# A three-layer transformer kernel on one core: reordered low parts, weight sums and turns

## What was changed

It moves instructions within the lists of ScalarE, VectorE and TensorE; none is added or left out. `x_sums` is issued in two halves with the low part of N1b between them. The first activations (`act_of(0)`) go ahead of P1's low part on VectorE, `gate_of(0)` ahead of the high part of the sums on ScalarE. `weight_sum("T4")` goes behind the low part of D0 (p = 0) and of Da (p = 3), and `result("C22", 0)` ahead of P4's low part. Turns for the next stage stand between the last products in two more stages and behind the attention's output product. Smaller moves touch the low part of the cumulated gate, the rounds for keys and values, the convolution's taps and the order of the output heads. The load queue's program is the same.

```diff
--- before.py
+++ after.py
@@ -1120,11 +1120,11 @@
 
                 weights("N1b")
                 block("P1", 0)
+                act.wait_ge(rstd, 2 * ST[stat] + 2)
+                gate_of(0, u0 + OP["N0b", 0], PAIR[0] if f else F0)
                 act.wait_ge(sx_ok, f + 1)
                 act.wait_ge(w_used, u0 + OP["N0b", 0] + 1)
                 act.activation(yhi[:, :, :], xsum, ACT.Copy).then_inc(sx_hi, 1)
-                act.wait_ge(rstd, 2 * ST[stat] + 2)
-                gate_of(0, u0 + OP["N0b", 0], PAIR[0] if f else F0)
                 block("P2", 0)
                 gate_of(1, u0 + OP["N1b", 0], GU)
                 act_out(0)
@@ -1574,10 +1574,10 @@
             split_at(6)
             head_scale(1, Z[:, :, 512:1024], FOX_H, FOX_DH)
             mem_round_lo(0)
-            split_at(7)
             dve.wait_ge(c_hi, 1)
             low = slice(64, CK)
             dve.tensor_tensor(cT[low, :], B[3][low, 0:S], cT[low, :].bitcast(F32), ALU.subtract).then_inc(c_out, 1)
+            split_at(7)
             evac(EV_IN + 2, 5, Z[:, 1, 1536:2048], PAIR[2], "h0")
             heads_out(HT_KF, KT[:, 2:4, :], G_KF)
             split_at(8)
@@ -1737,13 +1737,17 @@
                     .then_inc(dve_step, 1)
                 return steps[0]
 
-            def x_sums(total):
+            def x_sums(total, second):
 
                 dve.wait_ge(dve_step, total)
                 a11, a12 = xsum[:, 0:4, 0:P], xsum[:, 4:8, 0:P]
                 a21, a22 = xsum[:, 0:4, P:S], xsum[:, 4:8, P:S]
-                link(dve.tensor_tensor(a22, a21, a22, ALU.subtract))
-                dve.tensor_tensor(a21, a11, a21, ALU.subtract)
+                if not second:
+                    steps[0] += 1
+                    dve.tensor_tensor(a22, a21, a22, ALU.subtract).then_inc(dve_step, 1)
+                    dve.wait_ge(dve_step, steps[0])
+                    dve.tensor_tensor(a21, a11, a21, ALU.subtract)
+                    return
                 link(dve.tensor_tensor(a11, a22, a11, ALU.subtract))
                 dve.tensor_tensor(a12, a12, a11, ALU.add).then_inc(sx_ok, 1)
 
@@ -1814,11 +1818,12 @@
                     hi, lo = act_parts(d)
                     dve.tensor_tensor(lo[:, :], act_bank(d)[:, :], hi[:, :].bitcast(F32), ALU.subtract).then_inc(act_lo, 1)
 
-                x_sums(total)
+                x_sums(total, False)
                 weights("N1b")
-                block("P1", 0)
+                x_sums(total, True)
                 dve.wait_ge(rstd, 2 * ST[stat] + 2)
                 act_of(0, PAIR[0] if f else F0)
+                block("P1", 0)
                 dve.wait_ge(sx_hi, f + 1)
                 dve.tensor_tensor(ylo[:, :, :], xsum, yhi[:, :, :].bitcast(F32), ALU.subtract).then_inc(sx_lo, 1)
                 block("P2", 0)
@@ -1827,11 +1832,11 @@
                 block("P5", 0)
                 block("P6", 0)
                 block("P3", 0)
-                weight_sum("T4", f, 0)
                 block("P7", 0)
                 weights("D0")
+                weight_sum("T4", f, 0)
+                result("C22", 0)
                 block("P4", 0)
-                result("C22", 0)
                 weights("D1")
                 result("C12", 0)
                 weight_sum("T1", f, 1)
@@ -1844,12 +1849,12 @@
                     square_act(p - 1, 0)
                     square_act(p - 1, 1)
                     block("P6", p)
-                    if p not in ADDED_T4:
-                        weight_sum("T4", f, p)
                     block("P3", p)
                     block("P7", p)
                     act_out(2 * p)
                     weights("Da", p - 1)
+                    if p not in ADDED_T4:
+                        weight_sum("T4", f, p)
                     act_out(2 * p + 1)
                     block("P2", p)
                     result("C22", p)
@@ -1876,9 +1881,10 @@
                 act_out(FJ - 1)
                 if kv:
                     kv_round_lo(1)
+                if kv:
+                    kv_round_lo(2)
                 split_at(u0 + FFN_UNITS)
                 if kv:
-                    kv_round_lo(2)
                     kv_round_lo(3)
                 split_at(u0 + FFN_UNITS + 1)
 
@@ -1933,9 +1939,9 @@
             conv_gate(1)
             conv_evac(4)
             split_at(U_COUT, U_COUT + 1)
-            conv_taps(2)
             conv_lo(0)
             conv_lo(1)
+            conv_taps(2)
             conv_evac(5)
             conv_taps(3)
             conv_gate(2)
@@ -2058,8 +2064,8 @@
             combine(4)
             diff_max(11)
             o_sum(1)
+            o_norm(1)
             heads_lo(0)
-            o_norm(1)
             diff_max(12)
             evac(EV_V1, U_V1 + 1, VD[:, 1, HALF:D], PAIR[1], "h6")
             combine(5)
@@ -2547,11 +2553,11 @@
                                       not first)
                     ins.then_inc(w_used, 1)
 
-                def down_part(d, u, t, half):
+                def down_part(d, u, t, half, k0=0, k1=2):
 
                     hi, lo = act_parts(d)
                     slot = home(u)
-                    for k in range(2):
+                    for k in range(k0, k1):
                         c = slice(k * D + half * HALF, k * D + half * HALF + HALF)
                         x = slice((2 * k + t) * P, (2 * k + t) * P + P)
                         o = PAIR[half][t][:, :]
@@ -2632,22 +2638,35 @@
                 turn_act(FJ - 1, GROUPS - 1)
                 if kv:
                     kv_round(1)
-                down("Db", SQUARES - 1, (lambda: kv_round(2)) if kv else (lambda: None))
+                d, u = down_ready("Db", SQUARES - 1)
+                down_part(d, u, 0, 0)
+                down_part(d, u, 0, 1)
+                if kv:
+                    kv_round(2)
+                down_part(d, u, 1, 0)
+                d1, u1 = down_ready("DN2", 0)
+                down_part(d1, u1, 0, 0).then_inc(tok0_done, 1)
                 if kv:
                     kv_round(3)
-                d, u = down_ready("DN2", 0)
-                down_part(d, u, 0, 0).then_inc(tok0_done, 1)
-                down_part(d, u, 0, 1).then_inc(tok0_done, 1)
-                down_part(d, u, 1, 0).then_inc(tok1_half, 1)
-                if nxt:
+                down_part(d1, u1, 0, 1).then_inc(tok0_done, 1)
+                down_part(d, u, 1, 1).then_inc(w_used, 1)
+                down_part(d1, u1, 1, 0).then_inc(tok1_half, 1)
+                if f == 0:
                     for j in range(4):
                         turn(nxt, 0, j, h, h_waits(nxt))
-                down_part(d, u, 1, 1).then_inc(w_used, 1)
+                down_part(d1, u1, 1, 1, 0, 1)
+                if f and nxt:
+                    turn(nxt, 0, 0, h, h_waits(nxt))
+                    turn(nxt, 0, 1, h, h_waits(nxt))
+                down_part(d1, u1, 1, 1, 1, 2).then_inc(w_used, 1)
+                if f and nxt:
+                    turn(nxt, 0, 2, h, h_waits(nxt))
+                    turn(nxt, 0, 3, h, h_waits(nxt))
 
             ffn(0, "ffn0", h_waits("ffn0"), nxt="ffn1")
-            ffn(1, "ffn1", h_waits("ffn1"), turned=True)
-
-            first_group(U_CIN, "cin", PAIR[0], h, h_waits("cin"))
+            ffn(1, "ffn1", h_waits("ffn1"), turned=True, nxt="cin")
+
+            first_group(U_CIN, "cin", PAIR[0], h, h_waits("cin"), turned=True)
             def conv_feed(p, is_b):
 
                 if not is_b:
@@ -2696,9 +2715,9 @@
                 if k < 2:
                     conv_feed(k + 2, True)
             last_group(U_COUT + 2, PAIR[1], "ffn2")
-            ffn(2, "ffn2", h_waits("ffn2"), turned=True)
-
-            ffn(3, "ffn3", h_waits("ffn3"), kv=True)
+            ffn(2, "ffn2", h_waits("ffn2"), turned=True, nxt="ffn3")
+
+            ffn(3, "ffn3", h_waits("ffn3"), kv=True, turned=True)
 
             def q_round(j):
 
@@ -2866,18 +2885,24 @@
             pe.wait_ge(w_lo, U_O + 2)
             for k in (4, 5):
                 out_heads(1, k, 0)
+            out_heads(0, 4, 1)
             heads_pair(3)
-            for k in (4, 5):
+            out_heads(0, 5, 1)
+            out_heads(1, 4, 1)
+            pe.wait_ge(ao_lo, 4)
+            for half in range(2):
+                for k in (6, 7):
+                    out_heads(half, k, 0)
+            for k in (6, 7):
                 out_heads(0, k, 1)
-            pe.wait_ge(ao_lo, 4)
-            for t in range(TOKS):
-                for k in (6, 7):
-                    out_heads(0, k, t)
-            for k in (6, 7):
-                out_heads(1, k, 0)
-            for k in range(4, KD):
+            for k in (5, 6):
                 out_heads(1, k, 1)
-            ffn(4, "ffn4", h_waits("ffn4"))
+            for j in range(2):
+                turn("ffn4", 0, j, h, h_waits("ffn4"))
+            out_heads(1, 7, 1)
+            for j in range(2, 4):
+                turn("ffn4", 0, j, h, h_waits("ffn4"))
+            ffn(4, "ffn4", h_waits("ffn4"), turned=True)
 
 
```

## The program it belongs to

```python
def swiglu(x, w_gu, w_down):            # D = 1024, FF = 2816, x: 256 x 1024 after rmsnorm
    gate, up = jnp.split(x @ w_gu, 2, axis=-1)
    return (jax.nn.silu(gate) * up) @ w_down

# second block, each layer l:
if l == N_A_LAYERS:
    k, v = shared_kv(h, kv_norm_g, w_kv)
h = h + 0.5 * rmsnorm_2(swiglu(rmsnorm_2(h, g[0]), ffn_w_gu[l, 0], ffn_w_down[l, 0]), g[1])
xn = rmsnorm_2(h, g[2])
mix = short_gated_conv(...) if l < N_A_LAYERS else diff_attention(...)
h = h + rmsnorm_2(mix, g[3])
h = h + 0.5 * rmsnorm_2(swiglu(rmsnorm_2(h, g[4]), ffn_w_gu[l, 1], ffn_w_down[l, 1]), g[5])
```

## Where the time went without the edit

| | before |
|---|---|
| median of 3 runs | 1271.92 us |
| profiled execution, its own time | 1271.37 us |
| its span | 1269.6 us |
| TensorE matmul busy | 1253.5 us (99%) |
| TensorE weight load busy | 1028.9 us (81%) |
| VectorE busy | 1042.7 us (82%) |
| ScalarE busy | 804.0 us (63%) |
| granted TensorE clock | 0.999 |
| DMA | 277.32 MB, mean 218 GB/s |

### Its profile

How to read it: one execution, slowest core, us unless ns; L and a number is a source line. 1 busy time by engine, 2 the same in 40 slices (tenths; PEclk the granted TensorE clock), 3 DMA queues, 4 the chain that set the end, 5 groups by cost and what they waited for, 6 DMA issues and landing times.

```text
span 1269.6 us, 15538 instructions
## 1 busy us (share of the span) xinstructions
PE 1253.5 (99%) x5897; PEld 1028.9 (81%) x5897; DVE 1042.7 (82%) x1035; ACT 804.0 (63%) x986; POOL 192.4 (15%) x224
## 2 busy tenths in 40 slices
PE   9999999999999999999999999999999999999998
PEld 7888878888888878788778888788888877788886
DVE  6766689999799996767899997999977568999984
ACT  6674576665576664645766664766656466766662
POOL 6142130110001100102201101111001003301100
PEclk9999999999999999999999999999999999999999
DMA  9537498997649955568979978389745535999931
GB/s 333 174 100 231 133 313 254 268 270 248 201 151 255 269 168 180 188 226 215 320 249 245 271 251 255 116 237 274 219 166 173 184 125 168 315 286 262 266 135 44
DMA packets 143002, 277.32 MB, mean 218 GB/s; under 512 B 8992, under 2 KB 39896, under 8 KB 142928
## 3 DMA queue, kind: packets, MB, share of 16 engines
q1 hardware_dynamic: 120192, 229.67, 51.6%
q0 software_dynamic: 22288, 45.54, 19.7%
q10 hardware_dynamic: 448, 1.12, 0.2%
HBM read 275.24 MB, written 1.05 MB: 218 GB/s over the span
## 4 chain that ended last, share of the span: by engine, by line
PE 77%; DVE 12%; issue 4%; ACT 3%; DMA 3%; POOL 0%; DVEq 0%; SPq 0%; ACTq 0%
PE B L2102 14%; PE B L2104 14%; PE B L2103 14%; DVE w_lo L1359 7%; PE B L2558 6%; PE B L2560 6%; PE B L2559 6%; PE T L2102 3%; PE T L2104 3%; PE T L2103 3%; DMA VD<-in_ffn_w_gu 2%; DVE VD L1378 1%; DMA Z<-in_ffn_w_gu 1%; ACT w_hi L1082 1%; ACT w_hi L768 1%
## 5 line engine op out<-in xcount | busy, mean ns | idle before, releaser
L1359 DVE TENSOR_TENSOR w_lo<-w_raw,w_hi 128x2048 fp32r<-128x2048 f32 x129 | 296.5, 2299 | 87.5 <-ACT w_hi L768 87.2
L768 ACT ACTIVATE w_hi<-w_raw 128x2048 fp32r<-128x2048 f32 x129 | 247.1, 1918 | 102.7 <-PE B L2560 60.3
L2102 PE MATMUL B<-w_hi,xt_lo 128*128 128x512 f32 x652 | 260.5, 400 | 5.1 <-DVE w_lo L1359 2.1
L2104 PE MATMUL B<-w_hi,xt_hi 128*128 128x512 f32 x652 | 254.7, 391 | 0.0
L2103 PE MATMUL B<-w_lo,xt_hi 128*128 128x512 f32 x652 | 254.0, 390 | 0.0
L2558 PE MATMUL B<-w_hi,act_lo 128*128 128x512 f32 x440 | 172.5, 392 | 0.8 <-DVE w_lo L1359 0.4
L2560 PE MATMUL B<-w_hi,act_hi 128*128 128x512 f32 x440 | 171.4, 390 | 0.0
L2559 PE MATMUL B<-w_lo,act_hi 128*128 128x512 f32 x440 | 171.3, 389 | 0.0
L2102 PEld LDWEIGHTS B<-w_hi,xt_lo 128*128 128x128 f32 x652 | 122.4, 188 | 36.1 <-issue 6.2
L2104 PEld LDWEIGHTS B<-w_hi,xt_hi 128*128 128x128 f32 x652 | 122.4, 188 | 26.4
L2103 PEld LDWEIGHTS B<-w_lo,xt_hi 128*128 128x128 f32 x652 | 122.6, 188 | 23.3
(11 more groups left out here) (330 smaller groups left out, 2110.0 us busy)
## 6 DMA issues: line engine op xcount, KB each, us to landing
w_raw<-in_ffn_w_down SPq DMA_DIRECT2D x88, 512.0 KB, 5.8
Z<-in_ffn_w_gu SPq DMA_DIRECT2D x64, 512.0 KB, 8.1
w_raw<-in_ffn_w_gu SPq DMA_DIRECT2D x48, 512.0 KB, 5.2
nat<-in_ffn_w_gu SPq DMA_DIRECT2D x32, 512.0 KB, 7.8
QT<-in_ffn_w_gu SPq DMA_DIRECT2D x32, 512.0 KB, 7.0
Z<-in_ffn_w_gu POOLq DMA_DIRECT2D x32, 512.0 KB, 8.8
w_raw<-in_conv_w_in SPq DMA_DIRECT2D x24, 512.0 KB, 4.7
w_raw<-in_w_down SPq DMA_DIRECT2D x22, 512.0 KB, 6.6
```

The costliest lines, as they stand in the source:

```text
L768: act.activation(whi[home(u)][:, :], raw[slot][:, :], ACT.Copy).then_inc(w_hi, 1)
L1359: dve.tensor_tensor(wlo[home(u)][:, :], src, whi[home(u)][:, :].bitcast(F32), ALU.subtract).then_inc(w_lo, 1)
L2102: pe.matmul(bank[:, :], lo[:, k, x], whi[s][:, c], start=first, stop=False, skip_group_check=more)
L2104: return pe.matmul(bank[:, :], hi[:, k, x], whi[s][:, c], start=False, stop=last, skip_group_check=more)
```

## Measured

Change in run time: +1.7%.

The changed kernel takes 1293.49 us (median of 6 runs, 1292.43 to 1294.17) against 1271.74 us before (6 runs, 1270.97 to 1272.7): a ratio of 1.0171, 95% interval 1.0158 to 1.0184. It is 21.8 us slower.

A forecast was written before the change was run, and what follows sets the result against it. The prediction took TensorE, busy 1253.5 of 1269.6 us, as the bound, with new stalls paid almost in full: 1271.9 plus 17 us for the late T4 minus 6 us of gains gives 1283 us, range 1275 to 1289.

The forecast's parts named there:

- a late T4 reaches D1: VectorE, all five gated blocks: T4 behind D0 delays P4, D1's low part and T1; D1's first product comes 3.2 us later.
- The size of that delay: D1 in each of five blocks: 3.2 us from late T1, up to 1 us from B12's load; taken as 3.4, together 17 us.
- the sum "1271.9 + 17 - 6": Whole kernel: starting time plus 17 us for late T4 in five blocks, minus 6 us of gains, giving 1283 us.
- The other moves: N1b between halves of x's sums 2.3 us; turns between last products 0.9 and 2.2; keys, convolution, heads 1.5; together 6 us.
- The rival way: Late T1 does not reach D1, only the gains are left: 1266 us; faster by over 0.2% was given 0.10.

## Review

### Why the time came out above the forecast

The main cause of the measured 21.8 us is the sum T4 of the first square, moved on VectorE from ahead of P7's low part to behind D0's. With T4 put back, and the short result C22 behind it, the kernel takes 1264.19 us in place of 1293.49 us; with these two moves alone added to the kernel before, it takes 1299.31 us in place of 1271.33 us. They cost 28 to 29 us, and the rest of the change gives back 7. With C22 left where the change has it and T4 one place earlier, ahead of D0's low part, 22.4 of the 29.3 us are gone, so the cost is T4's in the main and not C22's.

The forecast was 1283 us, with 1275 to 1289 us as the range; the measured 1293.5 us lies above it. Point by point:

- That a late T4 reaches D1 through P4's high part, P4's low part, D1's low part and T1, and delays it in each of five stages: right. That T1, put at 213.8 us, started at 213.79 is partly luck. The chain on VectorE ran 0.9 us ahead of the forecast and had ended by 212.9 us; then T1 waited 0.91 us for the load of B12, which the forecast had put at 214.9 us. D1's first product was put at 216.9 us or up to a microsecond later, and it started at 216.83.
- The size of that delay, 3.4 us in each stage and 17 us in all: nearly right. The five waits of D1 hold 18.2 us, and P4 ahead of it waits 2.4 us in all where P7 waited 1.2 us before. With the clock kept full, as told in the next point, the late T4 still cost 1284.70 - 1264.19 = 20.5 us, 4.1 us a stage, so this term was 3.5 us too small.
- The step that failed is the sum "1271.9 + 17 - 6": it charged each stall with its own length and nothing else, as if the products behind it ran as before. In the trace TensorE sits idle for 3.5 to 3.7 us ahead of D1, and around D1 the granted clock falls from 2.4 to 1.2 GHz, for 3.4 us in three of the stages and for 6.8 us in the other two, with matmuls 0.43 us apart in place of 0.23 us. The mean clock of the whole span falls to 0.990. With TensorE kept busy through the wait by repeated products, D1 starting at the same time, the clock stayed at 1.0 and the kernel took 1284.70 us: the slow clock alone costs 8.8 us, a term that the sum left out. Without it the kernel would have been where the forecast had it, within 2 us.
- The other moves, taken as 6 us of gain: right, 7.1 us with T4 put back (1264.19 us against 1271.33 us before). The low part of N1b between the halves of the sums of x was to remove stalls on the weights' low parts, and turns between last products those on the turned input's low part; both, 3.0 and 0.9 us, are gone from TensorE's waits. How the 7.1 us divide among the moves was not measured.
- The rival way, that the late T1 does not reach D1 and the time is 1266 us: it did not happen. With T4 back it is 1264.2 us.

The Trainium skill's page "TensorE: Matmul & The Clock Gate", under Terms, puts the penalty of a reduced clock at the time spent in it times the share of pulses left out. The mean clock of 0.990 over 1291.8 us means some 13 us of clock lost by that rule (an estimate; 1 us of it is there before as well, at 0.999). The run with the gap filled gave 8.8 us, so the measurement stays below the rule here.

Under the stall lies a more general cause. VectorE is nowhere near full over the span (81%), but in the first stage it worked before without a gap of more than 0.2 us from P3's low part to T1. In the new order it starts four pieces of work before their inputs are there: P7's low part waits 1.31 us for ScalarE, D0's 0.43 us, P4's 1.39 us (its high part cannot be written before T4 is), and T1 waits 0.91 us for the load of B12, which stands in the queue behind the one that waits for T4. That is 4.0 us; in all five stages it comes to 20.4 us, and TensorE, fed by these low parts, lost the 20.5 us named above. With D1's activations put ahead of T1, D1 hardly waited, but TensorE's idle time stayed the same (31.5 against 31.1 us), spread over products of the next square. The kernel took 1288.77 us. With B12 loaded ahead of B21, the gap ahead of T1 was gone, D1's waits fell by 5.1 us in all, and the kernel took 1284.58 us. With T4 just one place earlier, ahead of D0's low part, the gap ahead of P4's low part vanished and the kernel took 1271.13 us. The forecast had followed the chain through these waits, but it reckoned T1's delay from its start in the kernel before, 210.55 us. With the other moves in and T4 put back T1 starts at 209.35 us, so the late T4 delays it by 4.4 us, not by 3.2.

### What to carry to other kernels

When a piece of work is moved later in an engine's list, write down when the inputs of whatever takes its place are ready: on an engine without slack in that stretch, the gap that opens there is paid in full (4.0 to 4.2 us of gaps, 4.1 us of time a stage), and letting one reader pass the others only hands it to the next. Price a stall of TensorE twice, by its length and by the clock granted to the products that follow it, and where a wait of some microseconds cannot be avoided, see that TensorE has other work in it (8.8 us gained here, five waits of some 3.6 us filled in great part) or split it into several short ones (4.7 us gained, none longer than 1.9 us, and the clock stayed at 0.999). A change of many moves is worth taking apart: here undoing one of them turns 1.7% slower into 0.5% faster.

### What the runs showed of the hardware

The granted clock reacts to a single stall. Behind five idle times of 3.5 to 3.7 us it fell, and in the first stage it stood at 0.51 over 3.5 us. Behind five of 2.6 us, in the kernel with B12 loaded first, it fell four times (0.66 and 0.72 over stretches of 5 and 6 us) and stayed at 1.00 once, at 671 to 677 us. With waits of at most 1.9 us each, and the same idle time in all, the mean clock stayed at 0.999. So stalls of one length can cost different amounts in one run, and the sum of TensorE's idle time does not tell the time of a kernel.

A slow clock also hides in the busy time: the changed kernel's TensorE is busy for 1260.7 us against 1249.8 us with T4 put back, for the same 5897 matmuls. Not all such busy time is the clock's: with D1's activations ahead of T1, in many short stalls, TensorE is busy for 1256.2 us at the full clock.
